# Weight rows in DRAM: ordered by place within runs of four partitions, without holes

**Trace summary.** How to read it: one execution, slowest core, us unless ns; L and a number is a source line. 1 busy time by engine, 2 the same in 40 slices (tenths; PEclk the granted TensorE clock), 3 DMA queues, 4 the chain that set the end, 5 groups by cost and what they waited for, 6 DMA issues and landing times.

```text
span 558.1 us, 7332 instructions; the slowest of 8 cores (554.2 to 558.1 us)
## 1 busy us (share of the span) xinstructions
PE 457.9 (82%) x3092; PEld 252.1 (45%) x3092; DVE 112.8 (20%) x231; ACT 102.1 (18%) x188; POOL 33.0 (6%) x51
## 2 busy tenths in 40 slices
PE   0999999999999999999999676656676756677666
PEld 0999677878877758445333221212121212122112
DVE  1951843566252100210000000000000000000001
ACT  2851632434423212111000000000000000000001
POOL 1373000110010000011000000000000000000000
PEclk9999999999999999999999999999989999979999
DMA  8999999999999999999999999999999999999996
GB/s 238 330 339 341 341 344 331 335 344 328 341 343 334 336 351 341 339 344 341 331 344 338 339 341 339 336 332 340 341 335 344 349 324 343 339 336 329 341 342 200
DMA packets 26562, 185.56 MB, mean 333 GB/s; under 512 B 3105, under 2 KB 3618, under 8 KB 4258
## 3 DMA queue, kind: packets, MB, share of 16 engines
q1 hardware_dynamic: 26304, 185.03, 97.9%
q10 hardware_dynamic: 226, 0.07, 0.1%
HBM read 184.83 MB, written 0.26 MB: 332 GB/s over the span
## 4 chain that ended last, share of the span: by engine, by line
DMA 98%; SPq 0%; PE 0%; issue 0%; DVE 0%
DMA raw_x<-weights 27%; DMA raw_late<-weights 24%; DMA raw<-weights 22%; DMA raw_b<-weights 15%; DMA area_a<-weights 8%; DMA raw_own<-weights 3%; PE bank L862 0%; SPq L457 0%; SPq L513 0%; DVE mix L1590 0%
## 5 line engine op out<-in xcount | busy, mean ns | idle before, releaser
L871 PE MATMUL bank<-raw_late,area_c 128*64 128x512 f32 x272 | 68.7, 631 | 20.4 <-DMA raw_late<-weights 20.3
L871 PE MATMUL bank<-raw_x,area_c 128*64 128x512 f32 x200 | 49.1, 609 | 16.8 <-DMA raw_x<-weights 16.8
L1569 DVE COPY area_e<-bank 128x512 f32<-128x512 f32 x11 | 7.6, 692 | 259.1 <-PE bank L871 259.1
L871 PE MATMUL bank<-raw,area_c 128*64 128x512 f32 x160 | 38.4, 601 | 16.9 <-DMA raw<-weights 16.9
L814 ACT ACTIVATE area_e<-bank 128x512 f32<-128x512 f32 x11 | 6.6, 597 | 245.4 <-PE bank L871 245.4
L871 PEld LDWEIGHTS bank<-raw_late,area_c 128*64 128x64 f32 x272 | 19.1, 144 | 64.6 <-issue 39.6
L871 PE MATMUL bank<-raw_b,area_c 128*64 128x512 f32 x120 | 29.4, 601 | 12.8 <-DMA raw_b<-weights 12.8
L871 PEld LDWEIGHTS bank<-raw_x,area_c 128*64 128x64 f32 x200 | 13.0, 137 | 44.8 <-DMA raw_x<-weights 21.7
L836 PE MATMUL bank<-u_store,w_split 128*128 128x256 f32 x64 | 19.0, 297 | 13.8 <-DVE w_split L1288 13.8
L871 PEld LDWEIGHTS bank<-raw,area_c 128*64 128x64 f32 x160 | 10.4, 136 | 41.7 <-issue 23.0
L836 PE MATMUL bank<-w_split,u_store 128*128 128x512 f32 x64 | 26.2, 410 | 0.0
(11 more groups left out here) (263 smaller groups left out, 639.0 us busy)
## 6 DMA issues: line engine op xcount, KB each, us to landing
raw_x<-weights SPq DMA_DIRECT2D x45, 1024.0 KB, 9.2
raw<-weights SPq DMA_DIRECT2D x40, 1024.0 KB, 9.4
raw_late<-weights SPq DMA_DIRECT2D x39, 1024.0 KB, 9.2
raw_b<-weights SPq DMA_DIRECT2D x27, 1024.0 KB, 9.2
area_a<-weights SPq DMA_DIRECT2D x14, 1024.0 KB, 9.0
raw_own<-weights SPq DMA_DIRECT2D x6, 1024.0 KB, 9.2
raw_x<-xw SPq DMA_DIRECT2D x2, 1024.0 KB, 11.6
area_c<-weights SPq DMA_DIRECT2D x1, 1024.0 KB, 9.2
```

The lines of the kernel that those rows point to most:

```text
L871: mm = pe.matmul(ps[T * k:T * k + T, :], tile(k), w[:, k, :], start=start and T * k >= added, stop=stop, skip_group_check=added > 0)
L1569: dve.tensor_copy(up_sb, bank[ffn_bank(g, 1)][:, :]).then_inc(up_copied, 1)
```

**Old kernel.**

- measured, median of 2 runs: 558.87 us (558.62 to 559.12)
- the profiled execution: 559.78 us, its slowest core spans 558.1 us
- spans of the 8 cores: 554.2 to 558.1 us
- TensorE: busy 457.9 us, 82% of the span
- VectorE, ScalarE, GpSimd: busy 112.8, 102.1, 33.0 us
- HBM read: 184.83 MB on that core, 332 GB/s over the span
- DMA packets: 26562, 185.56 MB

**Reference program.**

```python
u = rms_norm(h, norm1_w[l])
proj = jnp.matmul(u, w_in[l])                       # 2048 -> 6152 columns
...                                                 # mLSTM heads, dilated attention heads -> mix
h = h + jnp.matmul(mix, w_out[l])                   # 2048 -> 2048
u2 = rms_norm(h, norm2_w[l])
ff = jax.nn.silu(jnp.matmul(u2, w_gate[l])) * jnp.matmul(u2, w_up[l])   # 2048 -> 5632, twice
h = h + jnp.matmul(ff, w_down[l])                   # 5632 -> 2048
```

**Change tried.** The unused 1024 bytes behind each row go, so rows lie 8192 bytes apart. Within a piece, the row of partition 4c + d lies at place 32d + c (c from 0 to 31, d from 0 to 3), and the source of each DMA is read as 32 by 4 rows to bring them back into order. The SBUF side, the sizes, the order of the transfers and all waits are the same.

```diff
-PITCH = 4 * COLS + 256
+PITCH = 4 * COLS
+STEPS = 4
...
+            def rows_of(p, cols):
+
+                return weights[p, :, cols].rearrange("(d c) f -> c d f", d=STEPS)
...
-                    sp.dma_start(slot[:, 0:half], weights[p, :, 0:half]).then_inc(last_landed, 16)
+                    sp.dma_start(slot[:, 0:half], rows_of(p, slice(0, half))).then_inc(last_landed, 16)
...
-                sp.dma_start(slot, weights[p, :, 0:PIECE * COLS]).then_inc(piece_landed[SLOT[p]], 16)
+                sp.dma_start(slot, rows_of(p, slice(0, PIECE * COLS))).then_inc(piece_landed[SLOT[p]], 16)
...
-    return np.pad(np.stack(pieces), ((0, 0), (0, 0), (0, PITCH - PIECE * COLS)))
+    by_step = np.stack(pieces).reshape(N_PIECES, P // STEPS, STEPS, PIECE * COLS).transpose(0, 2, 1, 3).reshape(N_PIECES, P, PIECE * COLS)
+    return np.pad(by_step, ((0, 0), (0, 0), (0, PITCH - PIECE * COLS)))
```

More of the change, by code:

```diff
@@ L500, in _ @@
                 if p == N_PIECES - 1:
-                    sp.dma_start(slot[:, 0:half], weights[p, :, 0:half]).then_inc(last_landed, 16)
+                    sp.dma_start(slot[:, 0:half], rows_of(p, slice(0, half))).then_inc(last_landed, 16)
                     for i, landed in enumerate((almost_landed, piece_landed[SLOT[p]])):
                         cols = slice(half + COLS * i, half + COLS * (i + 1))
-                        sp.dma_start(slot[:, cols], weights[p, :, cols]).then_inc(landed, 16)
+                        sp.dma_start(slot[:, cols], rows_of(p, cols)).then_inc(landed, 16)
                     continue
                 if p == N_PIECES - 2:
-                    sp.dma_start(slot[:, 0:half], weights[p, :, 0:half]).then_inc(half_landed, 16)
-                    sp.dma_start(slot[:, half:2 * half], weights[p, :, half:2 * half]).then_inc(piece_landed[SLOT[p]], 16)
+                    sp.dma_start(slot[:, 0:half], rows_of(p, slice(0, half))).then_inc(half_landed, 16)
+                    sp.dma_start(slot[:, half:2 * half], rows_of(p, slice(half, 2 * half))).then_inc(piece_landed[SLOT[p]], 16)
                     continue
-                sp.dma_start(slot, weights[p, :, 0:PIECE * COLS]).then_inc(piece_landed[SLOT[p]], 16)
+                sp.dma_start(slot, rows_of(p, slice(0, PIECE * COLS))).then_inc(piece_landed[SLOT[p]], 16)
                 if p == 1:
```

**Effect.** New time over old: 1.002, so close to no change.

The changed kernel takes 560.96 us (median of 42 runs, 559.14 to 591.62), the kernel before 559.67 us in the same comparison (41 runs). The ratio is 1.002, with a 95% interval of 1.0013 to 1.0028: a small loss, about 1.1 us, and within 2%. The profiled execution spans 560.2 us, 2.1 us more than before.

What follows compares the result with a forecast made beforehand. The weight stream was taken to bound the kernel from end to end: 541.0 us at 342 GB/s, 13.9 us for ends and unevenness, 0.8 us of median over span, summed to 555.7 us; predicted 555.5 us, range 542 to 571 us.

Steps and rivals of the forecast that it cites:

- What bounds the kernel: Whole kernel: the stream of weights bounds it from end to end; DMA moves 339 to 342 GB/s however busy TensorE is.
- No byte and no packet more: Weight transfers: the change takes away no byte moved and adds no packets, since a row of 8192 bytes stays one run.
- The dearer issue is hidden: Issue of each piece: a somewhat dearer issue would be hidden behind two pieces still in flight, so it adds nothing.
- raised by a little, to 342 GB/s: Rate of the weight stream: expected to rise from 340 to 342 GB/s, with DRAM addresses read together the only thing moved.
- the term of 541.0 us for the stream: Weight stream after the change: its time at 342 GB/s, against 544.2 us for 185.03 MB at 340 GB/s.
- 13.9 us for the two ends and the unevenness: Start, end and unevenness of the stream: the profiled span of 558.1 us less 544.2 us, expected to stay.
- The unpriced term: Weight reads in DRAM: the new addresses' effect on the rate, priced by no row, yet entered as a rise to 342 GB/s.
- old and new layout should both spread the reads: Rows within a piece: neighbours 9216 bytes apart before, 262,144 within a run and 8192 between runs after; both should spread reads.

**Why the prediction was right in its frame and wrong in its direction.**

**What bounds the kernel: right.** The forecast said that the stream of weights sets the time from end to end. The chain that ended last is 98% DMA before and after, and the loss appeared as a rate: from 280 to 545 us the mean of the eight cores fell from 339.2 to 336.6 GB/s with the DMA engines just as busy, and 0.8% of 265 us is the 2.1 us between the two profiled spans. Before 280 us the mean rate was the same (338.6 and 338.9 GB/s).

**No byte and no packet more: right.** The weights' queue moved 26304 packets and 185.03 MB in both.

**The dearer issue is hidden: right in the main.** The forecast put it at nothing, since two pieces are still in flight. The issue of one piece grew from 0.33 to 0.54 us. With every issue of the old kernel from the fourth piece on delayed by some 0.5 us, the mean span of a core grew by only 0.3 us (0.0 to 0.7), and with the three-dimensional source alone, on nearly the old addresses, by 0.5 us (0.2 to 0.8). The 171 delays are together some 85 us (an estimate), so nearly all of it is hidden, though not quite all.

**The size: the direction was wrong.** The forecast was 555.5 us, from a rate "raised by a little, to 342 GB/s". The measured ratio is 1.002 (1.0013 to 1.0028), 560.96 us, inside the range of 542 to 571 us. The step that failed is the term of 541.0 us for the stream: the forecast itself said that no row prices the new addresses, and a gain was put in all the same. Worked out in the forecast's own way, with 13.9 us for the two ends and the unevenness, the profiled span of 560.2 us leaves 546.3 us for the stream, or 339 GB/s in place of 342, and the kernel before had 544.2 us, or 340 GB/s. (The sum also makes 555.7 us; the 0.2 us to the forecast has no source.) The unpriced term should have stood at zero until something showed its sign.

**What was overlooked.** The forecast compared only the distances of rows within a piece, and said that old and new layout should both spread the reads. But 1024 unused bytes behind 128 rows also kept the pieces apart, and three pieces are in flight at once. Without the holes a piece begins 1,048,576 bytes behind the last one, where it had been 1,179,648.

**The main cause of the loss.** It is the missing holes, that is, the addresses, on the chip where the parts ran alone; the bytes are the same, and the dearer issue is at most a smaller part (the 0.5 us above). With the holes alone taken away from the kernel before, old order and old issue kept, the ratio was 1.0018 (1.0001 to 1.0035). On the same chip the changed kernel stood 2.7 us over the kernel before (2.3 to 3.2), and with the holes put back into it, 1.3 us under it (1.0 to 1.7), each beside its own runs of the kernel before. Which of the distances that the holes made is at work is shown only in part:

| what differed | mean span of a core |
|---|---|
| old order, old issue, holes taken away | +1.5 us (1.1 to 2.0) over the kernel before |
| changed kernel, 131,072 unused bytes put behind each piece, rows still 8192 bytes apart | -2.1 us (1.5 to 2.7), of the 2.7 us that the changed kernel lost on that chip |
| new order with holes, pieces 2 MiB instead of 1.125 MiB apart, on another chip | +4.1 us (2.9 to 5.5), or +2.9 us (1.8 to 4.0) from executions in which no core's clock was under 0.985 |
| old order, holes taken away, gap behind each piece put in, on that other chip | +1.3 us (0.4 to 2.3) over the kernel before |

In the changed kernel most of the loss went with the distance between pieces: the second row kept the rows, the order and the issue, and by the mean spans three quarters of the loss were gone (by the ratios, 1.0054 down to 1.0023, somewhat over half). The third row has the same sign with the rows held 9216 bytes apart. The fourth does not fit an account by the pieces alone: in the old order, with the pieces kept 1.125 MiB apart, nearly the whole loss of the first row was there, though measured on another chip. So the rows' distance is not ruled out as a part, in the old order perhaps the larger one. Nor is a third account: each change of the pieces' distance also changed how long a core's weights are in DRAM, and with it perhaps where the data of the cores lie to each other, which no run holds fixed.

The Trainium skill, page "DMA: Bandwidth & Descriptors", section "Latency and other measured facts", tells of copies that slow down when rows are a large power of two apart, from 512 KiB on, and advises to pad them by a few KiB or to lay tiles out contiguously, with channels of the memory that collide as an unproven inference. The runs here agree in direction for whole pieces 1 or 2 MiB apart, but at a much smaller size, 0.4 to 0.7% of the time; the contiguous layout, which is what taking the holes away made, was the slower one here, by 1.5 us.

**Why the order didn't pay.** With holes in both, the new order was 1.8 us faster (1.5 to 2.2) on one chip than the old order with a source of three dimensions and the same dear issue, and 1.3 us faster than the kernel before. On another chip the same kernel was 2.1 us slower than the kernel before (1.3 to 2.8), with the holes in place; the changed kernel did not run there, so what it would lose there, and by what, is not known. So the worth of the order is no larger than what chips or placements differ by, and its sign is open. Without holes, no run shows a gain from it. What happens in the memory, and why it varies from chip to chip, isn't settled by these runs: no trace shows the addresses' way through the memory.

**Why there was little to gain.** The stream ran at 339 GB/s before, and its best slices at 349 to 351. From 28 to 280 us TensorE was busy for 249.38 of 252 us, and recorded as many matmuls on a core whose stream ran at 331 GB/s (1918) as on one at 339 (1917): there its own work set its pace, although the stream, which ran on without a gap, set the end. Whether a much faster stream would have paid in that part is open. All layouts tried moved a core's mean span by -0.2% to +1.1%. The Trainium skill, page "HBM Reference", section "Specifications (TRN2)", gives about 358 GB/s for each core of a pair; the 339 GB/s here are 95% of that figure.

**What to carry to other kernels.**

When a kernel streams from DRAM at a rate that stays the same whatever the engines do, a change of layout can only move that rate: write down every distance that it changes, between rows, between the transfers in flight, and between buffers, not only the one that it was made for. Here transfers in flight together were slower 1 MiB or 2 MiB apart than 1.125 MiB apart, and in the changed kernel unused space behind each whole transfer gave most of the loss back without holes between rows; in the old order it is not shown to have helped, so try both. A difference of a few tenths of a per cent in such a kernel has to be seen on more than one chip before it is believed, and a term that no row prices goes into the sum as zero.

**What the runs showed of the hardware that was not expected.**

- The issue of a 1 MiB transfer takes 0.54 us of SyncE's queue with a source pattern of three dimensions, 0.33 us with two, whether the rows have holes between them or not.
- An issue 0.5 us later, with two pieces still in flight (a piece is about 3 us of the stream at 339 GB/s), cost 0.3 us in the whole kernel of some 560 us, though it came before 171 of the 174 pieces.
- The same kernel with the order by place and holes stood at 0.9972 (0.996 to 0.9984) of its predecessor on one chip and at 1.0053 (1.0007 to 1.0098) on another, and the predecessor itself had core means of 557.17 and 564.09 us there.
- The same change gave a ratio of 1.002 (1.0013 to 1.0028) in one comparison and 1.0054 (1.0035 to 1.0073, three executions) in another.
